# Reordering the long-convolution turns of an encoder kernel and moving the second prompt half to other buffers

## What was changed

The turns come in another order: (0,2), (0,3), (0,0), (1,2), (1,3), the first four pairs of (1,0), (0,1), the last four pairs of (1,0), (1,1). Stream 0 moves to the second set of z, split and class buffers; streams 2 and 3 use the first set, and stream 1 follows them in it. Its z is loaded once the last blocks of streams 2 and 3 are transposed. The gates keep their two buffers (prompt and sample), with the new order of turns. After the run of (0,1) and the last pairs of (1,0), both are joined one after the other, and (1,1) follows. The loads of the second head's data, of the first gates and of the output gates move from the end of the first splits to forward steps 2 to 10, and those of the output weights start two pairs later. The gaps become 3.2, 6, 8, 5 and 9 units (3.2, 3, 5, 9, 9 and 9 before). The three multiplications of VectorE for a pair are as they were.

```diff
--- before.py
+++ after.py
@@ -852,7 +852,7 @@
                         for b in range(2):
                             sp.wait_ge(stored[b], 16 * len(range(b, n0 + 1 + N_MIX, 2)))
                     elif z_from <= n < z_from + 3:
-                        st, s, half, z = ((0, 0, 0, ahead.z[0]), (2, 1, 0, ahead.z[1][:, 0:nts[1], :]), (3, 1, 1, ahead.z[1][:, nts[1]:, :]))[n - z_from]
+                        st, s, half, z = ((0, 0, 0, ahead.z[1]), (2, 1, 0, ahead.z[0][:, 0:nts[1], :]), (3, 1, 1, ahead.z[0][:, nts[1]:, :]))[n - z_from]
                         sp.dma_start(z[:, :, :], token_rows(tok_d, s, 2 * HY + half * HC, HC)).then_inc(ahead.z_loaded[st], 16)
                     elif n == z_from + 3:
                         sp.wait_ge(sem["g_stored"], 96)
@@ -1415,12 +1415,18 @@
     streams = [(s, half) for s in range(len(SEQS)) for half in range(2)]
     nts = [n // P for _, n in SEQS]
     n_tiles = [len(spectral_classes(s)) for s in range(len(SEQS))]
-    turns = [(0, 0), (0, 2), (0, 3), (1, 0), (1, 2), (1, 3), (0, 1), (1, 1)]
-    pairs = [(o, st, t) for o, st in turns for t in range(n_tiles[streams[st][0]])]
+    turns = [(0, 2), (0, 3), (0, 0), (1, 2), (1, 3), (0, 1), (1, 0), (1, 1)]
+    n_pairs = [n_tiles[s] for s, _ in streams]
+    early = n_pairs[0] // 2
+    runs = [(0, 2, 0, n_pairs[2]), (0, 3, 0, n_pairs[3]), (0, 0, 0, n_pairs[0]), (1, 2, 0, n_pairs[2]), (1, 3, 0, n_pairs[3]),
+            (1, 0, 0, early), (0, 1, 0, n_pairs[1]), (1, 0, early, n_pairs[0]), (1, 1, 0, n_pairs[1])]
+    pairs = [(o, st, t) for o, st, first, end in runs for t in range(first, end)]
     last_pair = {(o, st): max(g for g, pair in enumerate(pairs) if pair[:2] == (o, st)) for o, st in turns}
     first_pair = {(o, st): min(g for g, pair in enumerate(pairs) if pair[:2] == (o, st)) for o, st in turns}
+    sharers = {0: [x for x in turns if x[1] < 2], 1: [x for x in turns if x[1] >= 2]}
     lag, ring = 2, 3
-    turn_at = {(0, 0): 12, (0, 2): 16, (0, 3): 20, (1, 0): 28, (1, 2): 32, (1, 3): 36}
+    turn_at = {(0, 2): 8, (0, 3): 12, (0, 0): 20, (1, 2): 24}
+    load_at = {2: ("load_gate", 0, 2), 3: ("load", 1), 4: ("load_o", 0), 8: ("load_gate", 0, 0), 10: ("load_o", 1)}
 
     jobs = [(h, s) for h in range(HEADS) for s in (1, 0)]
     quad, W = 4, HD + 1
@@ -1445,14 +1451,22 @@
     def split_all(o, st):
         conv.extend([("split", 0.9, o, st, b) for b in blocks(st)])
 
-    def pair_step(g, count):
-        if g - lag >= 0 and (g - lag) < len(pairs):
-            conv.append(("inverse", 1.8, g - lag))
-            for o, st in turns:
-                if last_pair[o, st] == g - lag:
-                    conv.append(("back", 0, o, st))
-        if g < count:
+    def inverse_of(g):
+        conv.append(("inverse", 1.8, g))
+        for o, st in turns:
+            if last_pair[o, st] == g:
+                conv.append(("back", 0, o, st))
+
+    def pair_steps(first, end):
+        for g in range(first, end):
+            if g - lag >= first:
+                inverse_of(g - lag)
             conv.append(("forward", 0.9, g))
+            for turn in turns:
+                if turn_at.get(turn) == g:
+                    join_all(*turn)
+        for g in range(end - lag, end):
+            inverse_of(g)
 
     def join_all(o, st):
         nb = len(blocks(st))
@@ -1464,36 +1478,21 @@
         if o == 1:
             conv.append(("store", 0, st))
 
-    for st in (0, 2, 3):
+    for st in (2, 3, 0):
         split_all(0, st)
     leading = len(conv)
     conv.append(("gap", 3.2))
-    alone = first_pair[0, 1]
-    for g in range(alone):
-        pair_step(g, alone)
-        for turn in turns:
-            if turn_at.get(turn) == g:
-                join_all(*turn)
-                if turn == (1, 0):
-                    conv.append(("load_z", 0, 1))
-    conv.append(("gap", 3))
+    pair_steps(0, first_pair[0, 1])
+    join_all(1, 3)
+    conv.append(("load_z", 0, 1))
+    conv.append(("gap", 6))
     split_all(0, 1)
+    conv.append(("gap", 8))
+    pair_steps(first_pair[0, 1], first_pair[1, 1])
+    join_all(0, 1)
+    join_all(1, 0)
     conv.append(("gap", 5))
-    for g in range(alone, first_pair[1, 1] + lag):
-        pair_step(g, first_pair[1, 1])
-        for turn in turns:
-            if turn_at.get(turn) == g:
-                join_all(*turn)
-    conv.append(("gap", 9))
-    join_all(0, 1)
-    conv.append(("gap", 9))
-    for g in range(first_pair[1, 1], len(pairs)):
-        if g >= first_pair[1, 1] + lag:
-            pair_step(g, len(pairs))
-        else:
-            conv.append(("forward", 0.9, g))
-    for g in range(len(pairs), len(pairs) + lag):
-        pair_step(g, len(pairs))
+    pair_steps(first_pair[1, 1], len(pairs))
     conv.append(("gap", 9))
     join_all(1, 1)
 
@@ -1539,13 +1538,6 @@
             spent += heads[at][1]
             at += 1
     schedule += [(x[0],) + x[2:] for x in heads[at:]]
-    for n, step in enumerate(schedule):
-        if step[0] == "load":
-            near = [m for m in range(n, min(n + 12, len(schedule))) if schedule[m][0] == "back"]
-            if near:
-                schedule.insert(near[-1], schedule.pop(n))
-                break
-
     v_at, y_at, t_at, vy = {}, {}, {}, []
     before, vy_of, head_bank = {}, {}, {}
 
@@ -1606,7 +1598,7 @@
         split_slot[0] = p.sb("split0", [P, big, 2, HC])
 
         def slot(st):
-            return (0, 0) if st < 2 else (1, (st - 2) * big // 2)
+            return (1, 0) if st == 0 else (0, 0 if st == 1 else (st - 2) * big // 2)
 
         def z(st):
             i, b0 = slot(st)
@@ -1652,9 +1644,8 @@
 
         def gate_of(o, st):
 
-            i = slot(st)[0]
-            same = [x for x in turns if slot(x[1])[0] == i]
-            return i, same.index((o, st))
+            i = 0 if st < 2 else 1
+            return i, sharers[i].index((o, st))
 
         def run(handlers):
             for step in schedule:
@@ -1673,14 +1664,14 @@
                     s, half = streams[st]
                     i, n = gate_of(o, st)
                     if n:
-                        earlier = [x for x in turns if slot(x[1])[0] == i][n - 1]
+                        earlier = sharers[i][n - 1]
                         sp.wait_ge(sem["z_ready"], y_at[earlier + (len(blocks(earlier[1])) - 1,)] + 1)
                     sp.dma_start(gate_slot[i][:, 0:nts[s], :], token_rows(tok_d, s, o * HY + half * HC, HC)).then_inc(gate_loaded[i], 16)
 
                 def load_z(st):
                     s, half = streams[st]
-                    if st == 1:
-                        sp.wait_ge(sem["transposed"], t_at[0, len(blocks(0)) - 1] + 1)
+                    for old in (2, 3):
+                        sp.wait_ge(sem["transposed"], t_at[old, len(blocks(old)) - 1] + 1)
                     sp.dma_start(z(st), token_rows(tok_d, s, 2 * HY + half * HC, HC)).then_inc(z_loaded[st], 16)
 
                 def shuffle_classes(o, st, b):
@@ -1689,7 +1680,8 @@
                         for back in to_split[st]:
                             sp.wait_ge(back, 16)
                     if (o, st, b) == (0, 1, 0):
-                        sp.wait_ge(y_stored[0], 16 * (HC // P))
+                        for old in (2, 3):
+                            sp.wait_ge(y_stored[old], 16 * (HC // P))
                     sp.dma_start(classes(st)[b::len(blocks(st)), :, :].rearrange("w (t h) e -> w t (h e)", h=2),
                                  split(st)[:, b, :, :].rearrange("p h e -> p (h e)")).then_inc(to_classes[st], 16)
 
@@ -1709,9 +1701,8 @@
 
                     if b == len(blocks(st)) - 1:
                         i, n = gate_of(o, st)
-                        same = [x for x in turns if slot(x[1])[0] == i]
-                        if n + 1 < len(same):
-                            load_gate(*same[n + 1])
+                        if n + 1 < len(sharers[i]):
+                            load_gate(*sharers[i][n + 1])
 
                 def load_head(j):
                     h, s = jobs[j]
@@ -1742,14 +1733,13 @@
 
                 def load_out_weights(n):
                     if n == 0:
-                        for st in (2, 3):
-                            sp.wait_ge(y_stored[st], 16 * (HC // P))
+                        sp.wait_ge(y_stored[0], 16 * (HC // P))
                     sp.dma_start(ahead.wo_raw[:, n, :, :], w_out[n // (KD // 2), n % (KD // 2), :, :, :]).then_inc(ahead.wo_loaded[n], 16)
 
                 def load_first_outputs():
 
                     sp.wait_ge(head_stored[1], 16 * HEADS)
-                    for st in (2, 3):
+                    for st in (2, 3, 0):
                         sp.wait_ge(y_stored[st], 16 * (HC // P))
                     for b in range(2):
                         t = SEQS[1][0] // P + b
@@ -1769,19 +1759,17 @@
                     kind, args = step[0], step[1:]
                     if kind == "split":
                         shuffle_classes(*args)
-                        if args == (0, 0, nts[0] - 1):
```

(20 more changed lines are left out.)

## The program it belongs to

```python
def hyena_mix(x1, x2, v, kspec, bias):
    def long_conv(z, ks, d):
        zf = jnp.fft.rfft(z, n=2 * L, axis=1)
        return jnp.fft.irfft(zf * ks[None], n=2 * L, axis=1)[:, :L] + d * z
    z = x1.astype(F32) * long_conv(v.astype(F32), kspec[:, 0], bias[0])
    return x2.astype(F32) * long_conv(z, kspec[:, 1], bias[1])

def encoder_layer(x, ...):
    h = rmsnorm(x, norm1_g)
    proj = h @ w_in
    cp = dwconv3(proj[..., :CONV_CH], conv_w, conv_b)
    ...
    y_hy = hyena_mix(x1, x2, hv, kspec, hy_bias)
    ...
    hm = mlstm_bidir(q, k, v, gates)
    ...
    x = x + jnp.concatenate([y_hy, y_ml], axis=-1) @ w_out
    h = rmsnorm(x, norm2_g)
    u = dwconv3(h @ w_up, ffn_conv_w, ffn_conv_b)
    return x + (silu(gate) * val) @ w_down
```

## The kernel as it stood

| | |
|---|---|
| time, median of 3 runs | 2233.66 us (2230.48 to 2237.89) |
| the profiled execution's own time | 2233.33 us |
| its span in the profile | 2231.5 us |
| TensorE busy | 2148.8 us, 96% |
| VectorE busy | 1522.3 us, 68% |
| ScalarE busy | 932.3 us, 42% |
| mean granted TensorE clock | 0.988 |

### Its profile

How to read it: one execution, slowest core, us unless ns; L and a number is a source line. 1 busy time by engine, 2 the same in 40 slices (tenths; PEclk the granted TensorE clock), 3 DMA queues, 4 the chain that set the end, 5 groups by cost and what they waited for, 6 DMA issues and landing times. The chain is left out here.

```text
span 2231.5 us, 27320 instructions
## 1 busy us (share of the span) xinstructions
PE 2148.8 (96%) x10046; PEld 1789.3 (80%) x10046; DVE 1522.3 (68%) x2078; ACT 932.3 (42%) x1482; POOL 380.9 (17%) x350
## 2 busy tenths in 40 slices
PE   8999999999999799898899999999999999999998
PEld 7788888887878678777778878888888888888886
DVE  6677677555743468567546787569999999655554
ACT  5432233325533445455325543344444444442342
POOL 0221122100110101000000057312353433100000
PEclk9999999999999899899999999999999999999999
DMA  4444444543663876758735278633334433866553
GB/s 153 118 144 134 125 140 139 159 150 137 205 194 110 254 196 197 219 158 238 254 105 197 99 255 311 220 116 100 132 138 142 146 132 105 272 231 195 171 163 117
DMA packets 239165, 377.94 MB, mean 169 GB/s; under 512 B 17816, under 2 KB 143384, under 8 KB 239034
## 3 DMA queue, kind: packets, MB, share of 16 engines
q1 hardware_dynamic: 217802, 300.70, 43.8%
q0 software_dynamic: 19936, 72.10, 8.6%
q10 hardware_dynamic: 1296, 3.41, 0.4%
HBM read 252.08 MB, written 98.11 MB: 157 GB/s over the span
## 5 line engine op out<-in xcount | busy, mean ns | idle before, releaser
L128 PE MATMUL in_acc<-in_h_hi,in_w_hi 128*128 128x512 f32 x464 | 190.2, 410 | 0.2 <-DVE in_h_lo L1188 0.2
L130 PE MATMUL in_acc<-in_h_hi,in_w_lo 128*128 128x512 f32 x464 | 181.6, 391 | 0.0
L129 PE MATMUL in_acc<-in_h_lo,in_w_hi 128*128 128x512 f32 x464 | 181.1, 390 | 0.0
L130 PE MATMUL mlp_bank<-down_d_hi,down_s_lo 128*128 128x512 f32 x462 | 179.8, 389 | 0.0
L128 PE MATMUL mlp_bank<-down_d_hi,down_s_hi 128*128 128x512 f32 x462 | 179.8, 389 | 0.0
L129 PE MATMUL mlp_bank<-down_d_lo,down_s_hi 128*128 128x512 f32 x462 | 179.8, 389 | 0.0
L1070 ACT ACTIVATE in_w_hi<-in_w_raw 128x1024 fp32r<-128x1024 f32 x58 | 61.4, 1059 | 213.4 <-PE in_acc L130 213.2
L128 PE MATMUL mlp_bank<-mlp_s_hi,up_w_hi 128*128 128x512 f32 x352 | 138.3, 393 | 1.8 <-DVE up_w_lo L2972 1.8
L129 PE MATMUL mlp_bank<-mlp_s_lo,up_w_hi 128*128 128x512 f32 x352 | 137.7, 391 | 0.0
L130 PE MATMUL mlp_bank<-mlp_s_hi,up_w_lo 128*128 128x512 f32 x352 | 137.7, 391 | 0.0
L2898 ACT ACTIVATE down_s_hi<-down_s_raw 128x1408 fp32r<-128x1408 f32 x42 | 58.0, 1381 | 168.8 <-PE mlp_bank L130 168.8
(11 more groups left out here) (306 smaller groups left out, 5582.5 us busy)
## 6 DMA issues: line engine op xcount, KB each, us to landing
in_w_raw<-arg_w_in_t SPq DMA_DIRECT2D x58, 512.0 KB, 3.6
down_s_raw<-s_scratch SPq DMA_DIRECT2D x42, 704.0 KB, 4.4
up_w_raw<-arg_w_up_t SPq DMA_DIRECT2D x44, 512.0 KB, 3.8
wide_raw<-arg_w_up_t SPq DMA_DIRECT2D x44, 512.0 KB, 3.6
filt_tab<-arg_fwd SPq DMA_DIRECT2D x32, 512.0 KB, 3.8
mix_classes<-mix_split SPq DMA_DIRECT2D x48, 256.0 KB, 8.8
mix_kf<-k_scratch SPq DMA_DIRECT2D x48, 256.0 KB, 3.4
mix_split<-mix_classes SPq DMA_DIRECT2D x48, 256.0 KB, 5.0
```

The lines of the kernel that those rows point to most:

```text
L128: pe.matmul(out, w_hi, x_hi, start=first, stop=False, skip_group_check=joins)
L129: pe.matmul(out, w_hi, x_lo, start=False, stop=False, skip_group_check=joins)
L130: return pe.matmul(out, w_lo, x_hi, start=False, stop=last, skip_group_check=joins)
```

## A guess before measuring

In the middle stage TensorE was busiest, 342 of 400 us, so the change could only win or lose its idle time, which lies on the path to the end. Terms: -5 - 6 - 9 + 7 + 4 = -9 us, so 2224 us, range 2208 to 2237.

## On the chip

The kernel now needs 0.85% more time.

The changed kernel takes 2252.42 us (median; 2249.12 to 2255.83), the kernel before 2233.35 us in the same runs: a ratio of 1.0085, with a 95% interval of 1.0073 to 1.0098. It is slower by 19 us, where 9 us less were forecast.

What follows compares the result with a forecast made beforehand.

Steps and rivals of the forecast that it cites:

- three waits of the kernel before: TensorE's idle waits of 5.8, 5.6 and 8.1 us in the middle stage, forecast to give 5, 6 and 9 us.
- two new hand-overs: Middle stage: waits for the gate of (1,0) and for stream 1's z, forecast to add 7 and 4 us.
- The gate was expected at 7 us: Ahead of the joins of (1,0): gate load takes 11.2 us to land, splits and head steps in between; 7 us added.
- The second half's input was expected at 4 us more: Stream 1's z: load of 9.5 us against a gap of 6 units, classes against 8; 4 us added.
- The gain at the start was expected at 5 us: First forward product, which waited 5.8 us for classes: four shuffled blocks of a sample half now suffice; 5 us less.
- The pacing of the first loads was expected to give 6 us: Inverse product at 766, which waited 5.6 us behind the heap of loads, and eight half-speed matmuls after it: 6 us saved.
- The gain at the last turn was expected at 9 us: First forward product of (1,1), which waited 8.1 us for classes and restarted slowly: joining (1,0) covers this, 9 us less.
- The strongest way in which it could end slower: Both hand-overs stop TensorE for whole transfers, later head data cancel pacing, clock falls: 2242 us; slower by over 0.3%: chance 0.15.

## Review

### Why the prediction was wrong

**The cause.** The change makes TensorE wait for two transfers of 1 MB that can be issued only once their buffer is free, and are needed at once. The second pass's gate of the first prompt half now shares its buffer with the gate of the other half, joined directly before: TensorE waited 13.9 us for it. With this gate alone loaded early, in halves, the ratio to the kernel before fell from 1.0085 to 1.0022, about 14 of the 19 us. The input of the second prompt half waits until the last blocks of the sample have left its buffer: 11.4 us. With this input loaded in halves as well, the first half earlier, and a head's 2.5 MB moved behind it, the ratio was 1.0003. The two hand-overs together are the whole loss. The second is worth about 5 us of it (2241.34 against 2236.38 us), known less well, since its stop came back in part further on.

**Which steps failed.** The forecast for the middle stage was 20 us of gains at three waits of the kernel before and 11 us of cost at two new hand-overs, -9 us in sum. The stage took 17 us more, 26 us off. As sized below from the traces, 16 of the 26 are gains that did not come, 7 the price of the gate and 3 that of the second half's input. The gains weigh most: even with the costs as forecast, 4 us of gain would have left the kernel slower. A run bears this out: with both transfers loaded early the kernel was not 20 us faster than the one before but the same (1.0003, from 0.9986 to 1.0019).

**The gate was expected at 7 us and cost about 14.** The mechanism and the transfer were named rightly, and the row then at hand said 11.2 us from issue to landing. From that I took off 4 us for work in between. But the gate was issued not when its buffer came free (1010.7 us, after the last join) but 6.8 us later, because SyncE works through its list in order and was still issuing the end of eight shuffles back and five shuffles into classes. Those 6.8 us used up the steps that I had counted, the splits, the first joins and the head's steps, which TensorE had all done by 1017.2 us. And the transfer itself then took 13.1 us, behind that traffic. A median over loads at different moments was too low for this one. The kernel before would have shown it: its gate issued at the same point (1016.48 us, also between shuffles into classes) took 14.0 us. After the stop the clock cost a little more: granted 0.51 from 1020 to 1030 us, where TensorE did nothing (0.51 is its lower level, 1.2 GHz), and four join matmuls at 1031.56 took 1.92 us, where four at 1005.81 had taken 1.03.

**The second half's input was expected at 4 us more and came to about 7.** TensorE's stops from the load of this input to the first forward product were 2.8, 2.7, 1.0 and 2.2 us before, 8.7 in sum; after, they were 11.4, 1.0 and 1.4, with 1.6 at the inverse products that follow, 15.4 in sum. I had compared the 9.5 us of a transfer with the gap's 6 units as if these were microseconds of work on TensorE. The gap held mostly the norm of a head, work of VectorE and a little of ScalarE: TensorE had not one matmul from 920.2 to 931.7 us. Part of the stop would have been there without the late transfer: ScalarE, which copies the splits, was busy with that norm and the next head's exponentials, or waiting for them, until 928.1 us. With the input loaded in halves its first copy began at 927.7 instead of 933.8 us, 6 us sooner where the stop had been 11.4.

**The gain at the start was expected at 5 us and was about 1.** The first forward product did go 6.4 us sooner (736.38 instead of 742.82), and right behind it TensorE stood 4.3 us for the keys that ScalarE was copying, which are done at 741.6 us (742.1 before), as ScalarE first has the copies of the splits, a table load and eight exponentials to do. The old wait of 5.8 us hid this one. Against the stage's start the first attention product was 1.3 us sooner.

**The pacing of the first loads was expected to give 6 us and gave nothing that can be measured.** With the loads in one heap again the changed kernel had a ratio of 1.0083 (1.0056 to 1.011), against 1.0085. That difference is uncertain by some 6 us, but the profiles show no gain either: up to the end of the stop for the second half's input the run with the heap was 1.4 us quicker. In the changed kernel the stop of 5.6 us went, and in its place came 3.2 us for the second head's data and 4.8 us ahead of the first splits of the second pass, where VectorE was behind with its products and the head's norm.

**The gain at the last turn was expected at 9 us and was about 3.** The first forward product of the second half's second pass no longer waits (8.1 us before). But two forward products later the inverse waits 4.4 us, because VectorE first finishes two weightings of a head's state (1.29 us together) and before that stood for ScalarE, and these inverse products run slowly (eight took 3.37 us, elsewhere 1.89). From the end of the work ahead of the old wait to the end of the stage it was 62.9 us (1024.9 to 1087.8); from the same forward product to the end it is now 60.3 us (1044.3 to 1104.6).

**The sum.** With these sizes it is -1 - 0 - 3 + 14 + 7 = +17 us, and the stage took 17.2 us more. The sizes are read from the waits of two profiles, so the close agreement is partly luck; the runs confirm about 14 us for the gate and 5 rather than 7 for the input. The strongest way in which it could end slower, both hand-overs stopped for the whole of their transfers, was named, with 2242 us; the stops did come so. Its price was 10 us too low: it kept the gains at the start and at the last turn, 14 us together, of which about 4 came.

**The rival explanation: the transfers as a whole are the limit, and a moved load only moves the stop.** For the gate it is wrong: loaded early, its stop is gone and 14 us with it. For the hand-over of the sample's buffers it is right in part. With the wait for the second half's input gone, TensorE waited 8.5 us for its classes. The first shuffle into them left 2.7 us after its split was copied, held by a store of the sample's results; the last left 4.1 us after the last copy (937.85 and 933.76 us), behind two transfers of a head, and took 8.9 us to land. The copies themselves were late through ScalarE, which is no matter of transfers. With a head's 2.5 MB moved behind these shuffles the wait fell to 5.3 us, but then the head's data were missed (5.9 us; ratio 1.0045 instead of 1.0003). The Trainium skill says in "DMA: Bandwidth & Descriptors", section "Issuing engines are not separate DMA queues", that transfers started by SyncE, ScalarE and GpSimd run on the same 16 engines and interleave. The runs agree: the store is issued by ScalarE, and with SyncE's 2.5 MB out of its way it landed 5.8 instead of 9.0 us after its issue. The same page, section "Queues, rings and completion order", says that each of these 16 engines consumes descriptors in ring order. That agrees as well: issued ahead of the head's 2.5 MB instead of behind them, the input landed after 8.6 instead of 11.3 us; yet the time stayed (2254.8 us, ratio 1.0079), since the classes were then waited for 3.3 us longer. Whether some order of all these transfers brings the changed kernel below the kernel before is open; beyond these runs none was tried.

### What to carry to other kernels

When two streams come to share a buffer, look at the one load that refills it: it is issued after the last use, and later still if the issuing engine has a row of other transfers ahead of it; all of its latency, with what is then in the queues, is a stop for the engine that needs it (13.9 us here), unless the engine that waits has work of its own in between. Take the latency from a load at that place (14.0 us in the kernel before), not from a median (11.2 us). Count the work in the waiting engine's own instructions, not in units of the schedule. And before a wait is booked as a gain, look for the second wait that it hides: of 20 us of expected gains here, about 4 were real.

### What the runs showed of the hardware

A gate transfer of 1 MB, the one that is waited for, took 13.1 us to land where the transfer engines were fully busy. Columns as in the stretches above, for the stretches of the two stops in the changed kernel:

```profile
916.00:932.00 16.00, 4.50 (x26) 3.62 (x25) 9.82 (x15) 8.06 (x21) 3.15 (x2) 0.77 0.83 262
999.00:1031.00 32.00, 18.23 (x93) 15.94 (x91) 12.80 (x19) 12.50 (x29) 5.65 (x2) 0.83 1.02 246
```

And for one stretch of the kernel before:

```profile
916.00:932.00 16.00, 13.19 (x59) 11.15 (x58) 13.16 (x20) 6.18 (x15) 0.00 (x0) 0.89 1.01 350
```

Busy all the time in both (1.02 and 1.01), they moved 246 GB/s in the one stretch and 350 GB/s in the other. A full share was thus no fixed rate here. Which of the transfers makes the difference was not separated; shuffles between the split and the class buffers are about half of what ran in the slow stretch (sixteen of 256 KB, 4.2 MB, of the 7.9 MB that 246 GB/s make in 32 us; an estimate from these numbers).
